# Sixteen attention steps of a layer over the mixing units and two merge branches

## The diff under test

Steps 0 to 7 run one for every two mixing units, steps 8 to 15 one for every three of the first 24 merge units. The transposes of a step move into the middle of a unit; scores and values stay behind a unit. Head 0's sum of squares is placed in mixing unit 8, those of heads 1 to 3 in merge units 1, 13 and 25, before the unit's second weight tile. The value tiles get a buffer of their own, the gate tiles lie where queries and keys of heads 0 and 1 were, the merge units use other PSUM banks, and the first block's late norm (layer 0 alone) gets tiles and a semaphore of its own. The parts below stand in the order TensorE, VectorE, ScalarE.

```diff
-                def attention_values(s):
-                    hd, i = s // QT, s % QT
+                def attention_transposes(s):
+                    if s > 0 and s % QT == 0:
+                        pe.wait_ge(head_root_ready, layer * LAYER_HEADS + s // QT)
+                    if (layer, s) == (0, 11):
+                        pe.wait_ge(late_root_ready, 1)
                     pe.wait_ge(probs_ready, prb.due())
-                    for a in range(i + 1):
+                    for a in range(s % QT + 1):
                         ins = pe.transpose(b_cmp[:, a * P:(a + 1) * P], prob[:, 0, a * P:(a + 1) * P], ident)
                     ins.then_inc(probs_transposed, ptp.up())
+                def attention_values(s):
+                    hd, i = s // QT, s % QT
                     if s < 15:
                         attention_scores(s + 1)
                     pe.wait_ge(probs_copied, ptr.due())
...
                 def mixed(slot, k):
+                    if k == 7 and slot == 8:
+                        square_sum(b_cmp)
+                    if k == 5 and slot % 2 == 1:
+                        attention_transposes(slot // 2)
...
-                    if slot < 15:
-                        attention_values(slot + 1)
-                square_sum(b_r0)
+                    if slot % 2 == 1:
+                        attention_values(slot // 2)
+                def merged_beside(n, k):
+                    if n in (1, 13, 25) and k == 1:
+                        square_sum(b_cmp)
+                    if (layer, n) == (0, 9) and k == 1:
+                        square_sum(b_cmp, src=tile_d)
+                    if n < 24 and n % 3 == 2 and k == (3 if n % 6 > 3 else 5):
+                        attention_transposes(8 + n // 3)
+                for n in range(36):
...
+                    if n == 4:
+                        pe.wait_ge(y_tile_ready, y_rdy.due(9))
+                    if n == 28:
+                        pe.wait_ge(y_tile_ready, y_rdy.due(3))
...
+                    if n < 24 and n % 3 == 2:
+                        attention_values(8 + n // 3)
...
+                for n in range(36):
...
+                    stepped = n < 24 and n % 3 == 0
+                    if stepped:
+                        step_maxima(8 + n // 3)
+                    if j < 4:
+                        scaled(gate_tiles[j], merge_bank[j], ub, i)
+                        if stepped:
+                            step_probs(8 + n // 3)
+                        if n in (0, 12, 24):
+                            attention_out()
+                        hd = 1 + n // 12
+                        if n % 12 in (2, 3):
+                            head_inverse(hd, n % 12 - 2)
+                        if n % 12 == 3:
+                            head_out(hd)
+                        if layer == 0:
+                            late_norm(n)
+                        continue
...
+                for n in range(36):
+                    ub, j = ul + L_MERGE + n // 12 * 12, n % 12
+                    if n < 24 and n % 3 == 0:
+                        attention_step(8 + n // 3)
+                    ahead(ub, j)
+                    if n in (1, 13, 25):
+                        head_root()
...
+                    if n < 24 and n % 3 == 2:
+                        attention_copy(8 + n // 3)
+                    if n % 6 < 4:
+                        act.wait_ge(evac, ub + (j + 5))
+                        g = gate_tiles[n % 6]
+                        act.activation(g, g, ACT.Sigmoid).then_inc(activated, res.up())
```

More of the change, by code:

```diff
@@ L51 @@
 PH = 4
+LAYER_HEADS = 4
 POOL_WINDOWS = (2, 4, 8, 16)
@@ L223, in build @@
         kn = w1(4 * S, 4 * S).rearrange("p (h s) -> p h s", s=S)
-        vn = m[:, 4:8, :].rearrange("p h (a f) -> p h a f", f=P)
+        vn = sb("vn", [P, LAYER_HEADS, S])[:, :, :].rearrange("p h (a f) -> p h a f", f=P)
+        gate_tiles = [w1(i * S, S) for i in (0, 1, 4, 5)]
+        late_tile = w1(8 * S, S)
+        merge_bank = [b_r0, b_r1, bank[0], bank[1]]
         first_unit_landed = sem("first_unit_landed")
@@ L252, in build @@
         root_ready = sem("root_ready")
+        head_root_ready = sem("head_root_ready")
+        late_root_ready = sem("late_root_ready")
         activated = sem("activated")
@@ L620, in _ @@
                 for j in range(8):
-                    if j == 7:
-                        load_table(ACT.Exp)
-                        attention_step(0)
                     ahead(ul + L_QK, j)
@@ L626, in _, with head_root @@
                         tile_root((tile_b, tile_c)[(j - 1) % 2], (b_r0, b_r1)[(j - 1) % 2][:, :], 1.0 / 64)
-                load_table(ACT.Exp)
-                attention_copy(0)
+                def head_root():
+                    load_table(ACT.Sqrt)
+                    act.wait_ge(square_sum_done, sump.due())
+                    act.activation(ssum[:, :], b_cmp[:, :], ACT.Sqrt, bias=eps, scale=1.0 / P)\
+                        .then_inc(head_root_ready, 1)
                 for k in range(16):
-                    if k < 15:
-                        attention_step(k + 1)
+                    if k > 0 and k % 2 == 0:
+                        attention_step(k // 2)
                     ahead(ul + L_MIX, k)
@@ L635, in _ @@
                         load_table(ACT.Exp)
[L636 to L656, removed]
+                        attention_step(0)
@@ new lines, in _ @@
+                    if k == 8:
+                        head_root()
+                        load_table(ACT.Exp)
+                    if k % 2 == 1:
+                        attention_copy(k // 2)
+                for n in range(36):
[4 more added lines that the diff above has]
+                    if n in (1, 13, 25):
+                        head_root()
+                    if (layer, n) == (0, 9):
+                        load_table(ACT.Sqrt)
+                        act.wait_ge(square_sum_done, sump.due())
+                        act.activation(late_tile, b_cmp[:, :], ACT.Sqrt, bias=eps, scale=1.0 / D)\
+                            .then_inc(late_root_ready, 1)
+                    if n < 24 and n % 3 == 2:
[4 more added lines that the diff above has]
+                        act.activation(g, g, ACT.Sigmoid).then_inc(activated, res.up())
+                    if n == 24:
+                        act.dma_start(prob[:, :, :], pT[layer]).then_inc(p_landed, 16)
@@ L1013, in attention_scores @@
                     ins.then_inc(scores_ready, score.up())
+                def attention_transposes(s):
[3 more added lines that the diff above has]
+                        pe.wait_ge(late_root_ready, 1)
+                    pe.wait_ge(probs_ready, prb.due())
+                    for a in range(s % QT + 1):
+                        ins = pe.transpose(b_cmp[:, a * P:(a + 1) * P], prob[:, 0, a * P:(a + 1) * P], ident)
+                    ins.then_inc(probs_transposed, ptp.up())
                 def attention_values(s):
                     hd, i = s // QT, s % QT
-                    pe.wait_ge(probs_ready, prb.due())
-                    for a in range(i + 1):
-                        ins = pe.transpose(b_cmp[:, a * P:(a + 1) * P], prob[:, 0, a * P:(a + 1) * P], ident)
-                    ins.then_inc(probs_transposed, ptp.up())
                     if s < 15:
@@ L1034, in _ @@
                 for j in range(8):
-                    if j == 7:
-                        pe.wait_ge(evac, ul + (L_QK + 10))
-                        attention_scores(0)
                     unit(ul + L_QK, j, 4, [bank4(j)], a_op(), 8,
@@ L1049, in _ @@
                         value_transposes(3)
-                attention_values(0)
+                pe.wait_ge(evac, ul + (L_QK + 10))
+                attention_scores(0)
                 def mixed(slot, k):
+                    if k == 7 and slot == 8:
+                        square_sum(b_cmp)
+                    if k == 5 and slot % 2 == 1:
+                        attention_transposes(slot // 2)
                     if k != 3:
@@ L1059, in mixed @@
                         square_sum(b_r1, ones2, tile_c)
-                    elif slot % QT == 0:
-                        square_sum(b_r0)
                     if 2 <= slot <= 5:
@@ L1071, in _ @@
                          lambda k, slot=slot: mixed(slot, k))
-                    if slot < 15:
-                        attention_values(slot + 1)
-                square_sum(b_r0)
-                y_rdy.due(9)
-                for br in range(3):
-                    ub = ul + L_MERGE + br * 12
[L1079 to L1090, removed]
+                    if slot % 2 == 1:
[8 more added lines that the diff above has]
+                for n in range(36):
+                    br, j = n // 12, n % 6
+                    ub = ul + L_MERGE + br * 12
+                    beside_n = lambda k, n=n: merged_beside(n, k)
+                    if n == 4:
[3 more added lines that the diff above has]
+                    if j < 4:
```

(92 more changed lines are left out.)

## The program it belongs to

```python
def second_block(x, p, ...):                    # DEPTH_2 = 2 layers
    h = x
    for i in range(DEPTH_2):
        u = rms_norm_2(h, norm_mix_g[i])
        a_in, c_x, c_b, c_c, q, k, v, gates = jnp.split(u @ w_in[i], split_at, axis=-1)
        y_a = multiscale_pool(a_in, pool_w[i], pool_scale[i])
        y_b = c_b * causal_depthwise_conv(c_c * c_x, conv_w[i])
        # 4 heads, two score maps each; keys up to the end of the query's 64-token chunk
        #   att = softmax(q1 k1) - lam * softmax(q2 k2);  o = att @ v
        o = diff_attention(rms(q1), rms(q2), rms(k1), rms(k2), v, lam)
        y_c = (rms_norm_2(o, sub_norm_g[i]) * (1.0 - lam_init)).reshape(...)
        g_a, g_b, g_c = jnp.split(jax.nn.sigmoid(gates), 3, axis=-1)
        h = h + (g_a * (y_a @ w_pool_out[i]) + g_b * (y_b @ w_conv_out[i])
                 + g_c * (y_c @ w_attn_out[i])) @ w_o[i]
        ...                                     # feed-forward of 4096, gated input p
    return h
```

## Where the time went without the edit

| | us |
|---|---|
| median of three runs | 2685.62 |
| the three runs | 2684.71 to 2685.66 |
| the profiled execution's own time | 2685.36 |
| its span in the profile | 2683.6 |
| TensorE (PE) busy | 2608.2 (97%) |
| VectorE (DVE) busy | 1571.2 (59%) |
| GpSimd (POOL) busy | 1524.4 (57%) |
| ScalarE (ACT) busy | 807.6 (30%) |
| chain that ended last, by engine | PE 79%, DVE 14%, issue 3%, POOL 2%, ACT 2% |
| mean granted TensorE clock | 0.994 of full speed |

### One profiled run, no edit

The page is one execution under the profiler, slowest core; times in us unless marked ns, Lnnn a source line. Parts: engine busy times, 40 slices in busy tenths (PEclk is TensorE's granted clock), DMA queues, the critical chain, the costliest instruction groups (busy, mean ns, idle before and its releaser), DMA issues.

```text
span 2683.6 us, 33283 instructions
## 1 busy us (share of the span) xinstructions
PE 2608.2 (97%) x11835; PEld 2088.8 (78%) x11835; DVE 1571.2 (59%) x2207; ACT 807.6 (30%) x1207; POOL 1524.4 (57%) x1824
## 2 busy tenths in 40 slices
PE   7899999999999999999999999999999999999999
PEld 5677777888888886678888888887667888888887
DVE  6467774378483869863465422657985237543365
ACT  2343544223222334423222112134443222112112
POOL 5734444567666663445566655765345556655576
PEclk9999999999999999999999999999999999999999
DMA  4311112222223231122222222232112222322223
GB/s 168 126 48 63 48 59 99 94 79 103 102 94 105 86 121 56 63 90 95 106 95 94 94 94 97 96 107 98 63 63 87 94 95 94 110 95 94 94 94 126
DMA packets 36832, 247.47 MB, mean 92 GB/s; under 512 B 4464, under 2 KB 4848, under 8 KB 7792
## 3 DMA queue, kind: packets, MB, share of 16 engines
q1 hardware_dynamic: 34704, 238.57, 25.1%
q10 hardware_dynamic: 2016, 7.35, 0.8%
HBM read 243.81 MB, written 2.10 MB: 92 GB/s over the span
## 4 chain that ended last, share of the span: by engine, by line
PE 79%; DVE 14%; issue 3%; POOL 2%; ACT 2%; DMA 0%; DVEq 0%; POOLq 0%; ACTq 0%; SPq 0%
PE bank L698 13%; PE bank L700 13%; PE bank L699 13%; PE both L698 12%; PE both L700 12%; PE both L699 12%; POOL w_lo L326 2%; DVE small L1302 1%; ACT prob L475 1%; PE bank L733 1%; DVE ssum L1687 1%; DVE prob L1709 1%; PE both L867 1%; DVE both L1295 1%; PE bank L853 1%
## 5 line engine op out<-in xcount | busy, mean ns | idle before, releaser
L326 POOL TENSOR_TENSOR w_lo<-raw,w_hi 128x256 fp32r<-128x256 f32 x1788 | 1502.1, 871 | 1068.6 <-ACT w_hi L382 1062.2
L382 ACT ACTIVATE w_hi<-raw 128x1024 fp32r<-128x1024 f32 x446 | 469.1, 1056 | 1028.8 <-PE both L700 506.0
L698 PE MATMUL bank<-a_hi,w_hi 128*128 128x512 f32 x1369 | 560.9, 410 | 0.0
L700 PE MATMUL bank<-a_hi,w_lo 128*128 128x512 f32 x1369 | 536.4, 392 | 0.0
L699 PE MATMUL bank<-a_lo,w_hi 128*128 128x512 f32 x1369 | 536.1, 392 | 0.0
L698 PE MATMUL both<-a_hi,w_hi 128*128 128x512 f32 x864 | 346.8, 401 | 10.8 <-POOL w_lo L326 10.0
L699 PE MATMUL both<-a_lo,w_hi 128*128 128x512 f32 x864 | 337.7, 391 | 0.0
L700 PE MATMUL both<-a_hi,w_lo 128*128 128x512 f32 x864 | 337.6, 391 | 0.0
L698 PEld LDWEIGHTS bank<-a_hi,w_hi 128*128 128x128 f32 x1369 | 259.0, 189 | 62.4 <-issue 11.5
L699 PEld LDWEIGHTS bank<-a_lo,w_hi 128*128 128x128 f32 x1369 | 259.3, 189 | 56.9 <-issue 6.9
L700 PEld LDWEIGHTS bank<-a_hi,w_lo 128*128 128x128 f32 x1369 | 258.5, 189 | 55.8
(11 more groups left out here) (281 smaller groups left out, 2998.9 us busy)
## 6 DMA issues: line engine op xcount, KB each, us to landing
raw<-stream SPq DMA_DIRECT2D x223, 1024.0 KB, 4.8
h<-xT SPq DMA_DIRECT2D x8, 256.0 KB, 6.0
h<-xT ACTq DMA_DIRECT2D x1, 2048.0 KB, 7.9
outT<-h SPq DMA_DIRECT2D x8, 256.0 KB, 2.2
h<-decay ACTq DMA_DIRECT2D x1, 1024.0 KB, 4.9
h<-rope ACTq DMA_DIRECT2D x1, 1024.0 KB, 7.0
prob<-pT ACTq DMA_DIRECT2D x2, 512.0 KB, 3.2
par<-par ACTq DMA_DIRECT2D x2, 408.0 KB, 3.0
```

Source lines behind the costliest of these rows:

```text
L326: pool.tensor_tensor(w_lo[:, s, part], raw[:, s, part], w_hi[:, s, part], ALU.subtract).then_inc(lo_done, 1)
L382: act.activation(w_hi[:, s, cols], raw[:, s, cols], ACT.Copy).then_inc(hi_done, 1)
L698: pe.matmul(dst, w_hi[:, s, cols], rhs_hi(k), start=start and k == 0, stop=False)
L700: ins = pe.matmul(dst, w_lo[:, s, cols], rhs_hi(k), start=False, stop=stop and k == nk - 1)
```

## Timing with the edit

Run time went up by 0.79%.

| | before | changed |
|---|---|---|
| median, us | 2685.64 (2684.71 to 2685.77, 4 runs) | 2706.51 (2705.09 to 2707.61, 4 runs) |
| ratio to before | | 1.0079, 95% interval 1.0066 to 1.0091 |
| span of the profiled execution, us | 2683.6 | 2705.0 |
| mean granted TensorE clock | 0.994 | 0.989 |

A forecast was written before the change was run, and what follows sets the result against it. TensorE sets the end in the layers, except behind mixing units, where VectorE is nearly full and TensorE waits. New waits and clock cost 36 us against 30 gained, plus 0.4: 6.4 slower, 2692.0 us, between 2675.0 and 2702.0.

The forecast's parts named there:

- The attention waits of 20.5 us and their clock go: Behind mixing units, TensorE's waits for probabilities (12.2 us) and transposes' copies (8.3) go; with clock and hidden time, 30 us gained.
- The merge gains 25 us of waits: New TensorE waits: units 1, 13 2.7 us each, 25 1.7, 28 4.6; 11.7 a layer, plus late norm 1.6.
- three operations on head 3: Before merge unit 28, VectorE's three operations on head 3 at 0.7 us each, part of a 4.6 us wait.
- The late norm's sum in unit 9: In unit 9 of layer 0, the late norm's sum adds a wait of about 1.6 us.
- The clock gives back 7 us, and some 4 more: In the merge, the 4.6 us idle costs 7 us of clock for both layers, the 2.7 us gaps some 4 more.
- The mixing units keep only 0.4 us: In the mixing units, what remains of TensorE's waits after the change adds only 0.4 us.

## Looking back

### Why the prediction was right in direction and too small

The main cause of the 20.9 us is that the waits for attention steps, which the change does take away, came back as larger ones: 40.5 us at places where TensorE needs a result that VectorE begins only after the unit just before, or finishes late, and 16.6 us lost to the lower clock behind them, against 25.2 and 6.5 us before. With three placements mended (the heads' sums of squares, head 3's inverse and the pooled products), and all steps still spread, the kernel took 2657.3 us, 49.2 below the changed kernel; 6.8 us of waits and 1.7 us of lower clock were left.

- *The attention waits of 20.5 us and their clock go.* Right, and too small. No wait at the transposes or the values is left in the changed kernel. The prediction counted 30 us with the clock and some hidden time; seen as idle or lost to the clock before were 31.7 us, 4.6 of them waits for other results than the attention's, and the span less these fell by about another 4 (2651.9 to 2647.8). The 4 us were not tested by themselves; gaps hidden behind the modelled ends of matmuls are the likely place.
- *The merge gains 25 us of waits.* Right place by place, a little small: units 1, 13 and 25 waited 16.8 us in both layers (forecast 14.2), unit 28 waited 11.6 (forecast 9.2). The price of three operations on head 3 had been taken from a copy out of PSUM, 0.7 us each; they took 1.13, 0.83 and 1.09, with GpSimd busy for 3.35 of the 5 us around them. The late norm's sum in unit 9 was forecast to wait 1.6 us and didn't: an attention step's scores and values stand between units 8 and 9. With the sums alone placed 4 us later the kernel took 2682.48 us, and with head 3 alone inverted earlier 2691.37.
- *The clock gives back 7 us, and some 4 more.* This step failed in size, in both directions. The prediction counted the whole fall of the clock around a long wait as lost, 3.4 us each, but part of it lay inside the wait, where it costs nothing more: the waits before unit 28 lost 3.9 us where 7 were forecast. The shorter waits before units 1 and 13 cost 7.8 us of clock where 4 were forecast, and those in the mixing units 4.9 where none were. Altogether it is 16.6 instead of 11. With most of unit 28's wait filled with useless matmuls the clock stayed at 1.00 behind it, and the unit's own matmuls took 2.2 and 1.4 us less in the two layers. The Trainium skill, page "TensorE: Matmul & The Clock Gate", section "What's actually happening", has the array's clock gated between 2.4 and 1.2 GHz by how busy the engine was; the trace agrees, with matmuls 0.43 us apart behind unit 5's wait, at 1.2 GHz, and 0.226 at 2.4.
- *The mixing units keep only 0.4 us.* This is the step that failed. The pooled products there waited 12.1 us in four places, and with the 4.9 us of clock that is 17 us. The prediction gave no reason for its 0.4. It let the attention waits vanish and took VectorE, which it called nearly full there, to keep up with a TensorE that no longer stands still. The same products already waited for VectorE in the kernel before, for 2.7 us (whole execution):

```profile
PE bank L1065 <- DVE td L1751: 2.4, 2, 1.2
PE bank L1065 <- DVE tb L1751: 0.3, 2, 0.2
```

These instructions of TensorE, changed kernel, show mixing unit 5:

```profile
1063.19 0.39 PE L717 MATMUL bank<-a_hi,w_lo 128*128 128x512 f32 x1
1067.32 1.13 PE L1088 MATMUL bank<-tb,par 128*128 128x512 f32 x2 [3.74 <-DVE tb L1783]
1067.88 0.89 PE L715 MATMUL bank<-a_hi,w_hi 128*128 128x512 f32 x1
1068.57 0.63 PE L716 MATMUL bank<-a_lo,w_hi 128*128 128x512 f32 x1
1068.99 0.63 PE L717 MATMUL bank<-a_hi,w_lo 128*128 128x512 f32 x1
```

TensorE is at the product at 1063.4 us and gets the pooled tile at 1067.3. With the products of units 3 and 5 placed 2.7 us later the kernel took 2700.85 us and 6.8 of the 12.1 us of waits were left. So the place explains about half; that the rest is VectorE's own work there is argued from its busy time, 4.41 of 5 us around unit 5. What a lighter VectorE would give in these units wasn't tried.

New costs of 28.4 (merge), 12.1 (mixing) and 16.6 us (clock) against 31.7 and about 4 that go make 21: the direction was right, the forecast of 6.4 us slower was a third of it, and the time lay 4.5 us above the range.

### What to carry to other kernels

When work of a nearly full engine is spread so that the engine that sets the end no longer waits, go through every remaining place where that engine consumes a result of the other, and ask how long after its latest input it comes: here a sum asked for 0.7 us after a unit whose evacuation had to come first cost 2.8 us on average, a head asked for at once 5.8. Move the consumer later within the unit, or the producer ahead of the unit just awaited; three such moves were worth 49.2 us, more than twice what the change had cost. And price an idle gap of TensorE with the slower stretch behind it, but only with what the engine works there: in the changed kernel 40.6 us of idle brought 16.6 us lost to the lower clock, and behind the two waits of 5.8 us it was 2.2 and 1.4 us, where the mean clock of the stretches suggested 3.4 each.

### What the runs showed of the hardware

VectorE's operations on two SBUF tiles took longer beside GpSimd. In the changed kernel, the same addition of 128x512 elements (start, duration) in the chains of the third and the fourth pooled tile; GpSimd was idle in the first group (0.00 us of work from 1050 to 1055) and at work in the second (4.71 of 5 us from 1060):

```profile
1051.69 0.69 DVE L1770 TENSOR_TENSOR tb<-ta 128x512 f32<-128x512 f32 x1
1052.42 0.69 DVE L1770 TENSOR_TENSOR td<-tb 128x512 f32<-128x512 f32 x1
...
1061.92 1.11 DVE L1770 TENSOR_TENSOR td<-tb 128x512 f32<-128x512 f32 x1
1063.07 1.11 DVE L1770 TENSOR_TENSOR tb<-td 128x512 f32<-128x512 f32 x1
```

The last chain of additions, the longest, ran mostly at 1.11 us an operation, and it is the one that unit 5's product waited for. The Trainium skill, page "SBUF — State Buffer", section "Who interferes with whom", says that a VectorE instruction with two SBUF inputs contends with a GpSimd instruction that reads SBUF; these rows agree, 0.69 against 1.11 us.

A wait of about 2.5 us did not always lower the clock: the one in mixing unit 3, 2.47 us in both layers, was followed by no lower stretch in layer 0 of the changed kernel, and by one of 0.66 in layer 1.
